# Output projection: square sums two units behind in two banks, norms spread over the next block's residuals

### What does this kernel compute?

```
merged = gates[..., :D] * y_a + gates[..., D:] * y_b
x = x + merged @ w_out                     # D = 1024
h2 = rms_norm(x, g_ffn)                    # x * rsqrt(mean(x*x) + eps) * g
gu = h2 @ w_gate_up
gate, up = gu[..., :FFN_HIDDEN], gu[..., FFN_HIDDEN:]
x = x + (jax.nn.silu(gate) * up) @ w_down
```

### Which lines change?

The square sum of unit n-2, instead of n-1, stands behind the matmuls of unit n, and the sums of even and odd blocks go to two banks; there are three tiles of squares instead of two. ScalarE makes the rstd of a block behind the square of chunk 2 of the next block. VectorE writes the norms of a block in five pieces (1, 1, 2, 2 and 2 chunks) behind the residuals of chunks 3 to 7 of the next block. Those of the last block stay behind everything.

```diff
--- before.py
+++ after.py
@@ -1493,7 +1493,7 @@
     F4 = [sb("f4_%d" % i, [128, TB], F32) for i in range(4)]
     mem.top = BASE + 104 * 1024
     xs4 = [sb("xs4_%d" % i, [128, TB], F32) for i in range(2)]
-    sq4 = [sb("sq4_%d" % i, [128, TB], BF16) for i in range(2)]
+    sq4 = [sb("sq4_%d" % i, [128, TB], BF16) for i in range(3)]
     wgu_c = sb("wgu_c", [128, 8, 256], BF16)
     wout = sb("wout", [128, 8, 1024], BF16)
     assert mem.top <= BASE + 132 * 1024
@@ -1509,7 +1509,7 @@
 
     LAST2 = place2[("O", 15)] % 4
     banks4 = [2 * ((LAST2 + 1 + q_ // 2) % 4) + q_ % 2 for q_ in range(6)]
-    SS4 = bank(2 * LAST2)
+    SS4 = [bank(2 * LAST2), bank(2 * LAST2 + 1)]
     groups4 = [(k_, n_) for n_ in range(2) for k_ in ("pa", "g0", "g1")] + [("pb", 0), ("pb", 1)]
     groups4 += [(k_, n_) for n_ in range(2, 32) for k_ in ("pa", "pb", "g0", "g1")] + [("w", n_) for n_ in range(32)]
     place4 = {e: i for i, e in enumerate(groups4)}
@@ -1574,16 +1574,17 @@
                 n = b * 8 + c
                 free4(pe, "w", n)
                 mm_group(pe, bank4("w", n), [(wout[:, k, c * 128:(c + 1) * 128], mg[:, k, bs]) for k in range(8)]).then_inc(*C.inc("pw4", n))
-                if n:
-                    square_sum4(pe, n - 1)
+                if n >= 2:
+                    square_sum4(pe, n - 2)
+        square_sum4(pe, 30)
         square_sum4(pe, 31)
 
     def square_sum4(pe, n):
         b, c = n // 8, n % 8
         pe.wait_ge("sq4", n)
-        if c == 0 and b:
-            pe.wait_ge("rstd2_ln", b - 1)
-        pe.e.matmul(SS4, lhsT=ones_bf[:], rhs=sq4[n % 2][:], start=(c == 0), stop=(c == 7)).then_inc(*C.inc("ss4", n))
+        if c == 0 and b >= 2:
+            pe.wait_ge("rstd2_ln", b - 2)
+        pe.e.matmul(SS4[b % 2], lhsT=ones_bf[:], rhs=sq4[n % 3][:], start=(c == 0), stop=(c == 7)).then_inc(*C.inc("ss4", n))
 
     def act_p4(act):
         a = act.e
@@ -1597,13 +1598,14 @@
         for n in range(32):
             b, c = n // 8, n % 8
             act.wait_ge("x1", n)
-            if n >= 2:
-                act.wait_ge("ss4", n - 2)
-            a.activation(out=sq4[n % 2][:], in_=yp[:, c, b * TB:(b + 1) * TB], func=AF.Square).then_inc(*C.inc("sq4", n))
-            if c == 7:
-                act.wait_ge("ss4", n)
+            if n >= 3:
+                act.wait_ge("ss4", n - 3)
+            a.activation(out=sq4[n % 3][:], in_=yp[:, c, b * TB:(b + 1) * TB], func=AF.Square).then_inc(*C.inc("sq4", n))
+            if c == 2 and b or n == 31:
+                b = b - 1 if c == 2 else b
+                act.wait_ge("ss4", 8 * b + 7)
                 r = rstd2[:, b * TB:(b + 1) * TB]
-                a.activation(out=r, in_=SS4, func=AF.Ln, scale=1.0 / D, bias=eps_t[:, 0:1]).then_inc(*C.inc("rstd2_ln", b))
+                a.activation(out=r, in_=SS4[b % 2], func=AF.Ln, scale=1.0 / D, bias=eps_t[:, 0:1]).then_inc(*C.inc("rstd2_ln", b))
                 act.wait_ge("rstd2_ln", b)
                 a.activation(out=r, in_=r, func=AF.Exp, scale=-0.5).then_inc(*C.inc("rstd2", b))
 
@@ -1622,10 +1624,10 @@
             dve.wait_ge("m2", n)
             v.tensor_tensor(out=mg[:, c, b * TB:(b + 1) * TB], in0=g1[:], in1=g2[:], op=ALU.add).then_inc(*C.inc("mg", n))
 
-        def normed4(b):
+        def normed4(b, c0, c1):
             bs = slice(b * TB, (b + 1) * TB)
             dve.wait_ge("rstd2", b)
-            for c in range(8):
+            for c in range(c0, c1):
                 v.scalar_tensor_tensor(out=x1n[:, c, bs], in0=yp[:, c, bs], scalar=gffn[:, c:c + 1], in1=rstd2[:, bs], op0=ALU.mult,
                                        op1=ALU.mult).then_inc(*C.inc("x1n", b * 8 + c))
 
@@ -1634,9 +1636,9 @@
             dve.wait_ge("pw4", n)
             dve.wait_ge("xs%d" % (n % 2), ("p4", n))
             v.tensor_tensor(out=yp[:, c, b * TB:(b + 1) * TB], in0=bank4("w", n), in1=xs4[n % 2][:], op=ALU.add).then_inc(*C.inc("x1", n))
-            if b and c == 5:
-                normed4(b - 1)
-        normed4(3)
+            if b and c >= 3:
+                normed4(b - 1, *((0, 1), (1, 2), (2, 4), (4, 6), (6, 8))[c - 3])
+        normed4(3, 0, 8)
 
 
     mem.top = BASE + 24 * 1024
@@ -1662,7 +1664,7 @@
         if n < 8:
             if n < 6:
                 pe.wait_ge("x1", 31)
-            elif n == 6:
+            else:
                 pe.wait_ge("rstd2_ln", 3)
             return
         n -= 8
```

### Where does the old version spend its time?

One profiled execution on the slowest core, in us unless ns is written; L12 is line 12 of the kernel. 1 busy time (PEld: TensorE's weight loads), 2 busy tenths in 40 slices (PEclk: granted clock), 3 DMA queues, 4 the chain that ended last, 5 costly groups with the idle time before them and its releaser, 6 DMA issues.

```text
span 2596.2 us, 36707 instructions; the slowest of 8 cores (2583.0 to 2596.2 us)
## 1 busy us (share of the span) xinstructions
PE 2340.8 (90%) x11834; PEld 1047.7 (40%) x11834; DVE 1124.6 (43%) x1655; ACT 1500.2 (58%) x2191; POOL 359.0 (14%) x428
## 2 busy tenths in 40 slices
PE   1687888969999999999999999888899889999998
PEld 0344444424344333433443334444444334444443
DVE  2676776764233423332333214566333352222323
ACT  1665665549999999999999982455222221011010
POOL 0121230300000000000000005567200001011110
PEclk7798998979999999999999999999899989999999
DMA  8444534122011101010101210000521424243536
GB/s 193 131 147 146 163 131 163 55 66 66 17 45 26 59 17 59 17 53 19 52 23 35 49 29 5 17 1 16 84 41 16 78 69 41 29 45 31 48 35 148
DMA packets 126328, 160.11 MB, mean 62 GB/s; under 512 B 76592, under 2 KB 79168, under 8 KB 125248
## 3 DMA queue, kind: packets, MB, share of 16 engines
q1 hardware_dynamic: 52864, 120.74, 15.2%
q0 software_dynamic: 73280, 37.03, 11.7%
HBM read 185.58 MB, written 8.66 MB: 75 GB/s over the span
## 4 chain that ended last, share of the span: by engine, by line
PE 65%; DVE 12%; ACT 7%; issue 6%; DMA 5%; POOL 5%; DVEq 0%; SPq 0%; ACTq 0%; POOLq 0%
PE psum L82 35%; PE psum L1018 14%; PE psum L1006 13%; ACT pt L1029 4%; DMA xs<-xT 3%; DVE rec L1069 2%; DMA yT<-f 2%; POOL gS L1174 1%; PE psum L990 1%; POOL rr L1220 1%; POOL OBt L1225 1%; POOL Qr L1181 1%; DVE y L1480 1%; DVE rr L1483 1%; DVE Kh L1043 1%
## 5 line engine op out<-in xcount | busy, mean ns | idle before, releaser
L1029 ACT ACTIVATE pt<-psum 128x1024 bf16<-128x1024 f32 x1024 | 951.4, 1140 | 53.3 <-PE psum L1006 44.0
L1018 PE MATMUL psum<-pt,Vp 128*128 128x512 bf16 x2048 | 611.4, 379 | 0.6 <-ACT pt L1029 0.6
L1006 PE MATMUL psum<-OA,Kh 96*128 96x512 bf16 x1024 | 307.4, 381 | 14.2 <-DVE Kh L1043 10.8
L1006 PE MATMUL psum<-QTodd,Kh 96*128 96x512 bf16 x1024 | 305.5, 379 | 5.8 <-DVE Kh L1043 5.4
L1018 PEld LDWEIGHTS psum<-pt,Vp 128*128 128x128 bf16 x2048 | 164.8, 97 | 298.3 <-issue 204.1
L1739 ACT ACTIVATE f<-psum 128x512 f32<-128x512 f32 x88 | 52.5, 597 | 350.9 <-PE psum L82 350.9
L1069 DVE RECIPROCAL rec<-psum 64x512 f32<-64x512 f32 x32 | 107.4, 3355 | 268.6 <-PE psum L1018 268.4
L1043 DVE SCALAR_TENSOR_TENSOR Kh<-psum,gg,rkb 64x1024 bf16<-64x1024 f32 x64 | 81.6, 1276 | 310.9 <-PE psum L990 310.4
L82 PE MATMUL psum<-x1n,wgu 128*128 128x512 bf16 x960 | 209.6, 380 | 0.0
L82 PE MATMUL psum<-wvall,xgb 128*128 128x512 bf16 x768 | 178.5, 382 | 0.5 <-DVE qr L848 0.2
L1752 DVE TENSOR_TENSOR actT<-psum,f 128x512 bf16<-128x512 f32 x88 | 60.9, 692 | 237.9 <-PE psum L82 237.9
(11 more groups left out here) (242 smaller groups left out, 3000.0 us busy)
## 6 DMA issues: line engine op xcount, KB each, us to landing
xs<-xT SPq DMA_DIRECT2D x192, 256.0 KB, 4.0
xr<-xR SPq DMA_DIRECT2D x64, 512.0 KB, 4.5
rkb<-rkd SPq DMA_DIRECT2D x64, 384.0 KB, 3.5
yT<-f SPq DMA_DIRECT2D x32, 256.0 KB, 4.2
wgu<-wgu POOLq DMA_DIRECT2D x30, 256.0 KB, 6.6
w<-w POOLq DMA_DIRECT2D x8, 512.0 KB, 9.1
wgu_c<-wgu POOLq DMA_DIRECT2D x14, 256.0 KB, 7.3
wdn<-wdown POOLq DMA_DIRECT2D x16, 224.0 KB, 6.1
```

The lines of the kernel that those rows point to most:

```text
L1006: m = pe.e.matmul(pair3(e)[:, i * 512:(i + 1) * 512], lhsT=Kh2[h % 2][:, kt * 128:(kt + 1) * 128], rhs=QT(h)[0:96, qb * TB:(qb + 1) * TB], ...
L1018: m = pe.e.matmul(po3(u), lhsT=Vp[:, kt, (h % 2) * 64:(h % 2) * 64 + 128], rhs=pt3[n % 3][:, i * 512:(i + 1) * 512], start=(kt == 0), stop ...
L1029: a.activation(out=pt3[n % 3][:], in_=pair3(("s", n))[:], func=AF.Exp).then_inc(*C.inc("exp", n))
```

### How fast was the old version?

| | |
|---|---|
| time before, median of 3 | 2598.79 us (2598.67 to 2718.96) |
| profiled execution, its own time | 2597.82 us |
| span of the slowest core (7) in it | 2596.2 us |
| spans of the eight cores | 2583.0 to 2596.2 us |
| granted clock of the cores, mean | 0.961 to 0.965 |
| TensorE busy, core 7 | 2340.8 us, 90% |
| VectorE, ScalarE, GpSimd busy | 43%, 58%, 14% |
| residuals of the output projection (line 1636) | start 2037.3 to 2126.1 us |

### Did it help?

The kernel now needs 0.84% less time.

| | before | changed |
|---|---|---|
| median time | 2598.73 us | 2578.18 us |
| ratio of the times, 95% interval | | 0.9916 (0.9903 to 0.9930) |
| profiled execution, its own time | 2597.82 us | 2576.77 us |
| spans of the eight cores | 2583.0 to 2596.2 us | 2564.1 to 2575.0 us |
| median of the eight spans | 2590.25 us | 2569.25 us |

The ratio leaves out executions in which the cores of one die ran at a lower clock, so it differs a little from the quotient of the medians. It says 18 to 25 us less, with 21.8 us in the middle; the forecast was 19 us.

What follows compares the result with a forecast made beforehand. TensorE was taken to set the pace in this stage and the feed-forward stage. Terms of 10.4 + 3.5 + 3 + 2 = 19 us gave 2580 us, between 2575 and 2588.

Steps and rivals of the forecast that it cites:

- The main mechanism: In the output projection, pace-setting TensorE stands 21.9 us before square sums, nearly all for ScalarE's square, which waits for VectorE's residual.
- The norm term: In three blocks eight norms hold VectorE 5.38 us and stall TensorE; two inner stalls give 10.4 us, the last about 3.5.
- The wait for rstd: At block boundaries ScalarE's wait for the eighth sum, with Ln and Exp, holds TensorE; removing it gives 3 us.
- The first block: The residual's DMA stays late there, but TensorE is one unit further when it ends: about 2 us gained.
- The lag: A residual and two norms take 2.0 us, about one unit; the second unit of lag hides it.
- The way to a slower kernel: Residual, norms and DMA into two buffers add up in 15 units: costs 30 us, 2610 us; over 2% slower, chance 0.01.

### Why was the prediction right, and where a step of it was off?

The forecast was 2580 us, 19 us less; 2578.18 us was measured, and the ratio gives 21.8 us less (18 to 25). The main mechanism was right. The closeness of the number owes something to errors that partly cancel: two terms were too small, one too large, and 2.4 us came at the end of the kernel, where none was forecast.

**Main cause: eight norms in one go on VectorE.** Before, they held VectorE for 5.38 us; the residual of the next unit stood behind them, its square behind that, and TensorE stood 3.8 us three times and then mostly ran at a granted clock near half (of the sixteen stalls inside the stage, two on each core, fifteen were followed by eight matmuls that took 3.0 to 3.6 us instead of 1.89). With the norms spread over the next block's residuals and nothing else changed, the kernel took 2582.04 us, ratio 0.9936 (0.9918 to 0.9953): 16.6 of the 21.8 us. The Trainium skill says ("TensorE: Matmul & The Clock Gate", in the section "Architectural detail: the array is 16× 32×32, not 1× 128×128") that VectorE's and ScalarE's queues are strictly first in, first out. The trace agrees: the matmuls of the residual that stood behind the norms had ended at 2077.5 us, and it started at 2081.6, when the norms were through.

**The norm term.** The prediction sized it at 10.4 us for the two inner stalls and 3.5 for the last one, 13.9 in all. By medians of the eight cores the stretches of the stage that hold the norms fell by 13.1 us with the norms spread alone, and the feed-forward stage behind, from its first to its last matmul, by 2.15 us (457.75 to 455.6): 15.2 us. The inner stalls were sized right: units 10 to 16 fell from 17.0 to 11.7 us, 18 to 24 from 17.2 to 11.7, so 5.3 and 5.5 against 5.2. The last was too small: 2.26 us in the stage and 2.15 us behind it are 4.4 us, not 3.5. The prediction had the feed-forward stage only start earlier; it also became shorter. Behind the last stall the feed-forward stage itself began below full clock (15 matmuls in 5 us at a granted clock of 0.67, against 25 at 1.00 in the changed kernel), and that cost had been put too low. This is the step that was mis-sized, by about 1 us.

**The wait for rstd.** The prediction said that ScalarE's wait for a block's last square sum, with Ln and Exp behind it, stops TensorE at the start of the next block, and put this at 3 us (1.83 + 0.55 + 0.55). It is real and separate: with the norms spread alone, TensorE's waits of 1.83 and 0.55 us at the first square sums of the second and third block stayed as they were. (The first is longer by 1.28 us, the length of the table load that ScalarE makes once ahead of Ln.) Measured over the two units at each boundary 4.4 us went; 3.5 of them are what the kernel before had above 1.94 us a unit, the other 0.9 us is residuals catching up from the first block. On four of the eight cores a wait of 0.33 to 1.14 us is left in the second block, behind that table load.

**The first block.** Predicted 2 us, for TensorE being one unit further when the late transfers end. Measured 0.7 us in the block and the 0.9 just named, 1.6 together. That rests on a small difference of medians with a spread from core to core of over 4 us (21 to 27 us for the block before), so it is not shown that the lag did it. Two runs speak against it: with one unit of lag and all else as changed the block took 22.2 us against 22.9, and with only the square sums changed (two units behind, two banks, later rstd) and the norms in one go, 24.4.

**The lag.** The prediction said that residual and two norms, 2.0 us, fill about one unit and that the second unit of lag hides it. The second unit was not needed for that: with the norms spread and one unit of lag two norms a unit cost TensorE under 0.1 us. The 2.0 us added lengths; from one residual to the next VectorE took 1.92 us, and TensorE's unit is 1.94. The whole of the second unit of lag was worth about 1.6 us: with it undone alone the output projection took 69.1 instead of 67.5 us, and the kernel 2581.42 us. And lag could not have stood in for the spreading: with only the square sums changed and the norms in one go the kernel took 2588.16 us, ratio 0.9963 (0.9951 to 0.9975). On its slowest core the inner stalls fell from 3.79 to 1.86 and 1.99 us, the one at the end, where no unit follows, only to 3.58.

**The way to a slower kernel** was that residual, norms and the transfer into two buffers add up in a unit. VectorE does now wait 24 us for these transfers, but behind TensorE's back: on the slowest core TensorE has no wait from the end of the first block to the end of the stage. With a third buffer the stretches with the norms took 33.7 us as against 33.4; what it gained, 4.9 us in the stage, lay in the first block and just behind it.

**What stays open.** The stretch from the start of the last matmul to the end, in which the outputs are stored, took 10.8 us in the median of the cores before and 8.4 us after. The change does not touch it. In the profiled executions, one of each kernel, it goes from 9.2 to 13.5 us over the cores before, from 7.2 to 11.9 after, and from 4.7 to 14.8 over the four other kernels. Whether these 2.4 us are chance or follow from the new times at which cores reach their stores was not settled. Without them the terms give, for the stretches with the norms, the boundaries, the first block and the feed-forward stage, 13.2 + 4.4 + 0.7 + 2.15 = 20.5 us against the 19 forecast.

### What carries over to other kernels?

A long run of independent work on an engine that also feeds the pacing engine costs roughly its length less the pacing engine's lead, and then often the clock: here 5.38 us of norms cost a stall of 3.79 us with one unit of lead and 1.86 us with two. Cut it into pieces that fit the slack of one unit of the pacing engine before adding buffers or lead; lead cannot help at the end of a stage, where nothing is left to run ahead into. And when an engine's idle time changes its releaser after a change, here from TensorE to a transfer, ask whether the pacing engine stands too: of 24 us of such waits a third buffer won back 4.9 us, in the first block and just behind it.

### What did the runs show of the hardware that was not expected?

Whether a stall is followed by a lower granted clock is not told by its length. In TensorE's timeline of the kernel before, on core 1, two stalls of 3.79 us went two ways:

```profile
2072.56 0.59 PE L1586 MATMUL psum<-sq,ones_bf 128*128 128x512 bf16 x1 [3.79 <-ACT sq L1602]
...
2072.94 3.00 PE L82 MATMUL psum<-mg,wout 128*128 128x512 bf16 x8
...
2094.06 0.38 PE L1586 MATMUL psum<-sq,ones_bf 128*128 128x512 bf16 x1 [3.79 <-ACT sq L1602]
...
2094.29 1.89 PE L82 MATMUL psum<-mg,wout 128*128 128x512 bf16 x8
```

Behind the first the sum took 0.59 us and the eight matmuls 3.00; behind the second all ran at full speed. That shows the price of the clock: units 18 to 24, which hold the second stall, took 15.6 us on this core and 17.0 to 17.5 us on the seven others. The lower clock can also come late (timeline of the kernel before, first block, core 7): one of 3.12 us was followed by a sum of 0.38 us, and longer groups came only behind the next one, of 2.27 us:

```profile
2049.56 0.38 PE L1586 MATMUL psum<-sq,ones_bf 128*128 128x512 bf16 x1 [3.12 <-ACT sq L1602]
...
2053.94 0.38 PE L1586 MATMUL psum<-sq,ones_bf 128*128 128x512 bf16 x1 [2.27 <-ACT sq L1602]
...
2054.15 2.55 PE L82 MATMUL psum<-mg,wout 128*128 128x512 bf16 x8
...
2057.94 3.62 PE L82 MATMUL psum<-mg,wout 128*128 128x512 bf16 x8
```

Short stalls are not always safe. In the changed kernel's core 4 the stalls of the first block (2.24, 0.70 and 2.01 us) were followed by groups of 1.89 us, and its granted clock read 1.00 in every window of 5 us from 2040 to 2140 us; on its core 1 a stall of 2.12 us was followed by eight matmuls in 3.47 us. At the end of the stage TensorE stood about 1.55 us for the last sum on all eight cores of the changed kernel, and the feed-forward stage took 455.6 us on each. With the norms spread alone it stood 0.20 and 1.55 us there, and on three cores that stage began at a lower clock and took 457.3 us. The window with the start of that stage on core 0 of that kernel:

```profile
2110.00:2115.00 5.00, 4.53 (x13) 1.73 (x14) 3.41 (x6) 2.18 (x4) 0.00 (x0) 0.66 0.00 0
```

What decides it was not settled. The Trainium skill describes in "TensorE: Matmul & The Clock Gate", in the section "What's actually happening" of the part on the clock gate, a gate that passes half the pulses or all of them, which is 1.2 or 2.4 GHz. The two lengths of one and the same group, 1.89 us and up to 3.62 us, agree with two levels.
